# An expert stream's first chunks, one early router flag, and a moved quarter: where two places, a count and a subtraction go

## The edit

It has four parts. (1) `low_quarter` of the events with half 1 of the head chunks 2 to 7 (12 of them) is issued on VectorE behind the sum of squares, and no longer ahead of it. (2) The nine places have another order. The first chunk of block 0 goes into the arena as soon as PE has turned the attention's outputs, the second into ring slot 1 when w_out's first half is split, the third into the arena when the last of the eight products of the projections is done, the fourth into ring slot 0 when the second half of w_out is split. (3) Block 1's expert is told by a flag (has expert 0 at most one block?), which GpSimd writes from the count of blocks, and its loads don't wait for the table. (4) The router's temporaries move within the arena, and the first two loads of the second transformer block wait for the second and fourth chunk of the last expert block instead of the first and second.

```diff
@@ -336,7 +336,8 @@
 
 EXTRA = 3
 PLACES = RING + EXTRA
-RING_ORDER = (1, 0, 4, 5, 2, 3)
+PLACE_ORDER = (6, 1, 7, 0, 4, 5, 2, 3, 8)
+EXTRA_AT = (9216, 5120, 13312)
 GROUP = 3
 GROUPED = 15
 MINBLK = S * TOPK // BLK
...
@@ -347,9 +348,9 @@
     return (RING * j + chunk) % PLACES
 
 
-def loads_before(slot):
-
-    return loads_into(slot, PRE_LOADS)
+def loads_before(place):
+
+    return loads_into(PLACE_ORDER[place], PRE_LOADS) if PLACE_ORDER[place] < RING else 0
 
 
 def program(nc, t, out):
...
@@ -481,13 +482,13 @@
         o_turned, oT_ready, merged_ready = map(sem, ("o_turned", "oT_ready", "merged_ready"))
         v_step, a_step, p_step = sem("vector_step"), sem("scalar_step"), sem("pool_step")
         out_sent = sem("out_sent")
-        (r_logits, r_onehot, r_counts, r_ranks, r_blocks, r_starts, r_flags, r_table, r_exp, r_sums,
+        (r_logits, r_onehot, r_counts, r_second, r_blocks, r_starts, r_flags, r_table, r_exp, r_sums,
          r_weights) = map(
-            sem, ("router_logits", "router_onehot", "router_counts", "router_ranks", "router_blocks",
+            sem, ("router_logits", "router_onehot", "router_counts", "router_second_block", "router_blocks",
                   "router_starts", "router_flags", "router_table", "router_exp", "router_exp_sums", "router_weights"))
         used = [sem(f"moe_used{i}") for i in range(RING)]
         extra_in = [sem(f"moe_extra_in{i}") for i in range(EXTRA)]
-        place_in = [loaded[s] for s in RING_ORDER] + extra_in
+        place_in = [loaded[s] if s < RING else extra_in[s - RING] for s in PLACE_ORDER]
         (raw_bias_in, bias_split, down_in, g_ready,
          g_turned, g_evac, hot_step, hot_shifted, m_hot, m_biased) = map(sem, (
              "raw_bias_in", "bias_split", "down_bias_in", "gate_sums_ready", "gate_sums_turned", "gate_sums_evac",
...
@@ -514,8 +515,8 @@
                 return ap.rearrange("p (a b c) -> p a b c", b=shape[1], c=shape[2])
             return ap
 
-        extra = [arena[:, 5120 + SLOT * i:5120 + SLOT * (i + 1)] for i in range(EXTRA)]
-        places = [ring[:, s, :] for s in RING_ORDER] + extra
+        extra = [arena[:, at:at + SLOT] for at in EXTRA_AT]
+        places = [ring[:, s, :] if s < RING else extra[s - RING] for s in PLACE_ORDER]
         h2n = area(0, NT, D)
         xe_rows = rows[:, 1280:1792]
         gate_c, up_c, sig, act_e = area(2048, 512), area(2560, 512), area(3072, 512), area(17408, 512)
...
@@ -671,9 +673,6 @@
                 load(c, w_in3[:, :, at:at + n])
             for b in range(2):
                 load(PROJ_LOAD + b, projs[b])
-            for n in range(2):
-                load(OUT_LOAD + n, w_out3[:, :, n * 512:(n + 1) * 512])
-
 
             def expert_weights(e, c):
 
...
@@ -687,20 +686,29 @@
                 for c in range(RING):
                     if c >= EXTRA:
                         sync.wait_ge(used[c - EXTRA], b)
-                    elif place_of(j, c) < RING:
+                    elif b > 1:
                         sync.wait_ge(used[c + EXTRA], b - 1)
                     expert_chunk(place_of(j, c), e, c)
 
-            for c in range(RING):
-                if c < 2:
-                    sync.wait_ge(pre_split, quarters_done(OUT_LOAD + c, 3))
-                else:
-                    sync.wait_ge(gemm_ready, G_OUT + c // 2 * 2)
+            load(OUT_LOAD, w_out3[:, :, 0:512])
+            sync.wait_ge(o_turned, 4)
+            expert_chunk(0, 0, 0)
+            load(OUT_LOAD + 1, w_out3[:, :, 512:1024])
+            sync.wait_ge(pre_split, quarters_done(OUT_LOAD, 3))
+            expert_chunk(1, 0, 1)
+            sync.wait_ge(gemm_ready, G_PROJ + 8)
+            expert_chunk(2, 0, 2)
+            sync.wait_ge(pre_split, quarters_done(OUT_LOAD + 1, 3))
+            expert_chunk(3, 0, 3)
+            sync.wait_ge(gemm_ready, G_OUT + 2)
+            for c in (4, 5):
                 expert_chunk(c, 0, c)
+            sync.wait_ge(gemm_ready, G_OUT + 4)
+            sync.wait_ge(r_second, 1)
+            grouped_block(1, 1, sync.value_load(tab[0:1, 56:57], min_val=0, max_val=1))
             sync.wait_ge(r_table, 1)
             blocks = sync.value_load(tab[0:1, 48:49], min_val=MINBLK, max_val=MAXBLK)
-            for b in range(1, GROUP):
-                grouped_block(b, b, sync.value_load(tab[0:1, b:b + 1], min_val=0, max_val=NE - 1))
+            grouped_block(2, 2, sync.value_load(tab[0:1, 2:3], min_val=0, max_val=NE - 1))
             with sync.Fori(GROUP, GROUPED, GROUP) as first:
                 for j in range(GROUP):
                     e = sync.value_load(tab[0:1, bass.ds(first + j, 1)], min_val=0, max_val=NE - 1)
...
@@ -785,6 +793,10 @@
             row_scales(3)
             pool.wait_ge(r_logits, 2)
             pool.memset(weightsT, 0.0).then_inc(m_gtsb, 1)
+            pool.wait_ge(r_blocks, 1)
+            i = step.on(pool.tensor_scalar(second_f[0:1], blocks_e[0:1], 1.5, None, ALU.is_lt))
+            pool.wait_ge(p_step, i)
+            pool.tensor_copy(tab[0:1, 56:57], second_f[0:1]).then_inc(r_second, 1)
 
             def power(c, n, mult, add, done):
 
...
@@ -2068,7 +2080,9 @@
             inverted = {}
             m = 0
             for event in TIMELINE:
-                if event[0] == "half":
+                behind_sums = (event[0] == "half" and event[3] == 1 and event[1] > 1 and
+                               event[1] in HEAD_CHUNKS)
+                if event[0] == "half" and not behind_sums:
                     for load, q in quarter_at(*event[1:]):
                         low_quarter(load, q)
                 if event[0] == "half" and event[3] == 1:
...
@@ -2085,6 +2099,9 @@
                             sumsq[:, at:at + nh],
                             squares[:, m % 2, 0:n].rearrange("p (h e) -> p h e", e=HD), AX,
                             ALU.add).then_inc(heads_summed, 1)
+                        if behind_sums:
+                            for load, q in quarter_at(*event[1:]):
+                                low_quarter(load, q)
                         dve.wait_ge(heads_scale, m + 1)
                         v3 = lambda ap: ap.rearrange("p (h e) -> p h e", e=HD)
                         x3 = v3(scaled[:, 0:n])
...
@@ -2294,7 +2311,7 @@
             after(n)
             n = step.on(dve.tensor_reduce(blocks_e[0:NE, :], flags[0:NE, 0:4], AX, ALU.add))
             after(n)
-            dve.tensor_scalar(blocks_e[0:1, :], blocks_e[0:1, :], 1.0, None, ALU.max)\
+            dve.tensor_scalar(blocks_e[0:2, :], blocks_e[0:2, :], 1.0, None, ALU.max)\
                 .then_inc(r_blocks, 1)
             after(gate_weights)
             n = step.on(dve.tensor_tensor(
...
@@ -2559,8 +2576,7 @@
                     first_left(n)
             copy_left(3)
 
-            for place in range(len(RAW_SLOTS), RING):
-                dve.wait_ge(used[expert_chunk_in(place)], blocks)
+            dve.wait_ge(used[5], blocks)
             for z in range(4):
                 read_out(dve, G_Z + z)
 
...
```

More of the change, by code:

```diff
@@ L446, in program @@
         merged = area(0, NT, D)
-        part = area(5120, 512)
+        part = area(3584, 512)
         xT = area(6144, KD, S)
@@ L531, in program @@
         gate_sumT, gate_sum = spot(1728, NT, P), spot(1984, NT, NE)
[L532 to L539, removed]
+        logits, top_v, top_f = area(3584, NT, NE), area(3648, NT, 8), area(3664, NT, 8)
+        onehot = area(3680, NT, TOPK, NE)
+        chosen, rank = area(3936, NT, NE), area(4000, NT, NE)
+        picked = area(4608, NT, TOPK, NE)
+        blocks_e, over = spot(1696, 1), area(4872, 4)
+        flags = area(4880, 64)
+        ex, exsum = area(4944, NT, TOPK), area(4952, NT)
+        table_f = area(4960, 64)
+        second_f = spot(1704, 1)
         loaded2 = [sem(f"loaded_second{i}") for i in range(len(RAW_SLOTS))]
@@ L636, in expert_chunk_in @@
         def expert_chunk_in(place):
-            return RING_ORDER.index(place)
+            return PLACE_ORDER.index(place)
         def everyone(name, at, n):
@@ L1027, in _ @@
             pe.matmul(ps[:, 2, NE:2 * NE], tris, chosen[:, 1, :], start=False, stop=True)\
-                .then_inc(r_ranks, 1)
+                .then_inc(r_counts, 1)
             pe.wait_ge(r_blocks, 1)
@@ L1098, in grouped_weights @@
                 lap = (RING * j + c) // PLACES
-                laps = lap + 1 + (loads_before(RING_ORDER[place]) if place < RING else 0)
+                laps = lap + 1 + loads_before(place)
                 pe.wait_ge(place_in[place], 32 * g + 16 * laps)
@@ L1103, in late_weights @@
             def late_weights(b, c):
-                laps = loads_before(RING_ORDER[c]) + 2 * GROUPED // GROUP - GROUPED + 1
+                laps = loads_before(c) + 2 * GROUPED // GROUP - GROUPED + 1
                 pe.wait_ge(place_in[c], 16 * b + 16 * laps)
@@ L2305, in _ @@
                 .then_inc(g_ready, 1)
-            dve.wait_ge(r_ranks, 1)
+            dve.wait_ge(r_counts, 2)
```

## The computation

```python
h = rmsnorm(x, norm_mix_g)
proj = h @ w_in                       # 1024 x 7424, in chunks of 512 columns
qg = partial_rope(rmsnorm(q, qn), pos)   # a norm per head of 64, for q and k
...
o_a, o_b = attention branches
merged = gates0 * (o_a @ w_proj_a) + gates1 * (o_b @ w_proj_b)
x = x + merged @ w_out
h2 = rmsnorm(x, norm_ffn_g)
logits = h2 @ w_router + b_router
topv, idx = lax.top_k(logits, 4)      # experts of each row
...                                   # rows grouped by expert into blocks
gu = xblk @ w_gate_up[e] + b_gate_up[e]      # 1024 x 2048: 8 MB
y = act(gu) @ w_down[e] + b_down[e]          # 1024 x 1024: 4 MB
...
x = second_block(x + ff, ...)
```

## Where the time went without the edit

| what | value |
|---|---|
| time, median of 3 runs | 2007.58 us (2006.33 to 2007.79) |
| the profiled execution: its time, its span | 2009.44 us, 2007.6 us |
| PE busy, DVE busy, ACT busy, POOL busy | 95%, 46%, 28%, 4% |
| first and last slices of 50 us: DMA | 251, 142, 157 GB/s ... 92 GB/s |
| slices from 351 to 1254 us: DMA | 419 to 428 GB/s |
| mean granted TensorE clock | 0.992 |
| w_gate_up chunks into the ring, issue to landing | 25.5 us median, x108 |
| w_in chunks, issue to landing | 8.2 us median, x14 |

### One profiled run, no edit

How to read it: one execution, slowest core, us unless ns; L and a number is a source line. 1 busy time by engine, 2 the same in 40 slices (tenths; PEclk the granted TensorE clock), 3 DMA queues, 4 the chain that set the end, 5 groups by cost and what they waited for, 6 DMA issues and landing times.

```text
span 2007.6 us, 24986 instructions
## 1 busy us (share of the span) xinstructions
PE 1906.2 (95%) x9972; PEld 1139.2 (57%) x9972; DVE 916.8 (46%) x1614; ACT 554.3 (28%) x825; POOL 81.1 (4%) x116
## 2 busy tenths in 40 slices
PE   7989999999999999999999999999999999999998
PEld 5767787333333233323323333687788887878886
DVE  5664556333333233223323323465656545556554
ACT  3444352111111111011111111222334434555442
POOL 1210000000000000000000000010320000000000
PEclk9999999999999999999999999999999999999999
DMA  7442228999999999999999999432226455445552
GB/s 251 142 157 84 95 98 319 423 426 428 428 428 428 427 428 428 427 427 428 428 428 428 428 427 428 187 140 99 100 77 222 155 207 184 150 152 195 182 180 92
DMA packets 106457, 560.30 MB, mean 279 GB/s; under 512 B 5904, under 2 KB 11280, under 8 KB 81808
## 3 DMA queue, kind: packets, MB, share of 16 engines
q1 hardware_dynamic: 102528, 551.61, 68.4%
q10 hardware_dynamic: 3856, 7.67, 1.2%
HBM read 558.21 MB, written 1.05 MB: 279 GB/s over the span
## 4 chain that ended last, share of the span: by engine, by line
PE 57%; DMA 28%; DVE 8%; ACT 3%; issue 3%; POOL 2%; SPq 0%; ACTq 0%; POOLq 0%; DVEq 0%
DMA ring<-in_w_gate_up_dram 25%; PE ps L1124 10%; PE ps L835 9%; PE ps L836 9%; PE ps L837 9%; PE ps L1148 4%; PE ps L1224 3%; DMA arena<-in_w_gate_up_dram 2%; DVE split_w L2029 2%; PE ps L1232 1%; PE ps L1063 1%; PE ps L895 1%; PE ps L1075 1%; POOL small L774 1%; PE ps L1349 1%
## 5 line engine op out<-in xcount | busy, mean ns | idle before, releaser
L1124 PE MATMUL ps<-ring,arena 128*64 128x512 f32 x1728 | 386.1, 596 | 40.6 <-DMA ring<-in_w_gate_up_dram 40.2
L1124 PEld LDWEIGHTS ps<-ring,arena 128*64 128x64 f32 x1728 | 118.0, 137 | 294.3 <-issue 212.8
L2411 DVE TENSOR_SCALAR arena<-ps 128x512 f32<-128x512 f32 x32 | 22.1, 691 | 545.5 <-PE ps L1124 545.5
L1988 DVE TENSOR_TENSOR split_w<-ring,split_w 128x1024 fp32r<-128x1024 f32 (+2 forms) x176 | 203.8, 1204 | 82.2 <-ACT split_w L1782 81.6
L835 PE MATMUL ps<-split_w,act_parts 128*128 128x512 f32 (+1 forms) x544 | 209.7, 386 | 2.0 <-issue 1.0
L837 PE MATMUL ps<-split_w,act_parts 128*128 128x512 f32 (+1 forms) x544 | 205.7, 378 | 0.0
L836 PE MATMUL ps<-split_w,act_parts 128*128 128x512 f32 (+1 forms) x544 | 205.2, 377 | 0.0
L1782 ACT ACTIVATE split_w<-ring 128x1024 fp32r<-128x1024 f32 (+2 forms) x176 | 171.7, 1032 | 110.1 <-PE ps L837 110.1
L1148 PE MATMUL ps<-ring,arena 128*64 128x512 f32 x864 | 191.4, 595 | 0.0
L1724 ACT ACTIVATE arena<-arena 128x512 f32<-128x512 f32 x32 | 20.2, 630 | 483.2 <-DVE arena L2411 483.2
L1148 PEld LDWEIGHTS ps<-ring,arena 128*64 128x64 f32 x864 | 59.8, 137 | 112.3 <-issue 112.3
(11 more groups left out here) (337 smaller groups left out, 2562.1 us busy)
## 6 DMA issues: line engine op xcount, KB each, us to landing
ring<-in_w_gate_up_dram SPq DMA_DIRECT2D x108, 2048.0 KB, 25.5
ring<-in_w_down_dram SPq DMA_DIRECT2D x54, 2048.0 KB, 22.9
ring<-in_f_w_dram SPq DMA_DIRECT2D x28, 2048.0 KB, 8.0
arena<-in_w_gate_up_dram SPq DMA_DIRECT2D x20, 2048.0 KB, 28.8
ring<-in_w_in_dram SPq DMA_DIRECT2D x14, 2048.0 KB, 8.2
arena<-in_w_down_dram SPq DMA_DIRECT2D x10, 2048.0 KB, 32.8
ring<-in_a_w_in_dram SPq DMA_DIRECT2D x8, 2048.0 KB, 7.9
ring<-in_b_w_qkv_dram SPq DMA_DIRECT2D x6, 2048.0 KB, 8.2
```

The source lines that it names most:

```text
L1124: mm = pe.matmul(ps[half, bank, :], xeT[:, 2 * c + j, :], w[:, j, col:col + 512], start=False, stop=(c == 3 and j == 1), skip_group_check= ...
L1988: dve.tensor_tensor(part_place(load, 1, k, n)[:, s_, :], raw_place(load, k, n)[:, s_, :], part_place(load, 0, k, n)[:, s_, :], ALU.subtract)\
L2411: dve.tensor_scalar(gate_c, ps[:, 1, :], 7.0, None, ALU.min).then_inc(m_clipped, 1)
```

## Timing with the edit

Run time stayed within half a per cent, down by 0.18%.

The changed kernel took 2003.04 us (median of 22 runs, 2000.68 to 2010.12) against 2007.74 us of the kernel before (22 runs, 2003.89 to 2010.96). The ratio is 0.9982, with a 95% interval from 0.9976 to 0.9989, which is a gain of 3.6 us with 2.2 and 4.8 us as its bounds; the two medians differ by 4.7 us. So the kernel is faster, by less than half of the 10.5 us that were forecast. The profiled executions have spans of 2000.2 and 2007.6 us.

What follows compares the result with a forecast made beforehand. VectorE's order pacing TensorE in the head stage and a gapless 428 GB/s DMA stream in the experts' stage were taken as bounds; 7.5 + 3.0 = 10.5 us less gave 1997 us, range 1992 to 2002.

Steps and rivals of the forecast that it cites:

- the quarter runs inside the wait for GpSimd: Head stage: one 1.18 us low quarter moves into VectorE's 2.12 us wait, cutting its cycle from 7.12 to about 5.9 us.
- TensorE's wait for the later quarter: Head stage, part of the slower case: TensorE also waits for the moved quarter; with slowed scales, 12 x 1.2 = 14 us lost.
- strongest way to the other side: Head stage: quarter slows GpSimd's scales by its whole length and TensorE waits too; 14 us lost, 2019 us; slower: chance 0.03.
- The step on TensorE's pace: Head stage: TensorE, 10.7% idle, then sets 6.36 us a unit; 0.76 us gained in some 10 of 12, about 7.5 us.
- The experts' stage: Experts: block 1's first three loads pace the DMA stream and go out 3.2 us sooner; 3.0 us counted as gain.
- the earlier chunks of block 0: Experts' stage: they fill time in which the DMA stream wasn't the limit, so gain near nothing.
- One reading under it: Experts' stage: DMA engines are nearly idle before block 1's first three loads at 349.52 us, so these loads pace the stream.
- The later first loads of the second transformer block: Second transformer block's start: these loads queue behind expert chunks anyway, so their effect is nothing.

## Looking back

### Why the prediction was wrong in size and right in direction

The sign held, and so did both places where the gain was looked for. The size did not: 1997 us (1992 to 2002) was forecast and 2003.04 us measured, 4.7 us less than before instead of 10.5 us. The forecast gave a chance of 0.93 to a gain of over 0.2%. The medians put it at 0.23% and the ratio at 0.18%, so even that is not clear. The main cause: GpSimd, for whose result VectorE was waiting, is held up while VectorE does the work moved into that wait, so that each head unit won 0.24 us and not 0.76 us.

**The step that failed: the quarter runs inside the wait for GpSimd.** The forecast put VectorE's low quarter of 1.2 us into the 2.1 us in which it waited for GpSimd's head scales, took the whole length off VectorE's cycle in a head unit (one chunk's sums, scales and rotation for one tile of rows), and let TensorE set the pace at 6.36 us a unit, a gain of 7.5 us. The wait didn't stay still. While VectorE subtracts two SBUF tensors, GpSimd is held up: its first small operation, which adds a constant to the sums, went from 0.24 to 1.14 us. Of the quarter's 1.22 us only about 0.24 us is hidden, and the unit goes from 7.12 to 6.88 us. The traces have the sum over the stage: the last twelve powers of GpSimd (its second operation, which raises the sums to -0.5) start from 47.75 to 126.15 us in the kernel before, 78.40 us, and from 46.78 to 122.59 us in the changed one, 75.81 us. That is 2.6 us, not 7.5 us. With the moved quarter as the only change the kernel took 2004.75 us, 2.4 us less than the 2007.16 us of the kernel before, run beside it.

That this is the main cause, and not TensorE's wait for the later quarter, was shown in three ways. With the quarter held until GpSimd's first operation was done, that operation had its 0.24 us again, and the power behind it grew from 1.67 to 2.70 us, with units of 7.01 us and a time of 2004.55 us: the delay follows the quarter. With other VectorE instructions in its place, GpSimd's operation took 0.24 us beside a copy out of PSUM and 0.61 us beside a subtraction of two SBUF tensors of the same 0.68 us; the copy lengthened the unit by 0.07 us and the subtraction by 0.44 us. Both write SBUF, so it is VectorE's reads of SBUF that matter. With GpSimd taken out of the unit (its scales made on VectorE, without the square root), and the quarter where the change puts it, units took 6.03 us and the kernel 1988.05 us, with TensorE busy 55.63 us of 56: the later quarter doesn't keep TensorE waiting, and it was GpSimd's part that kept the units at 6.88 us. The Trainium skill, SBUF — State Buffer, section Summary: rules for kernel authors, states that where VectorE has two SBUF inputs and the GpSimd operation reads SBUF, the second one to issue is fully blocked until the first finishes. The trace agrees: GpSimd's operation started 0.17 us behind a quarter of 1.22 us and ended 0.09 us after it.

**The trace of before could have told it.** The quarter was never beside GpSimd in the head stage, but the same kinds of operation met elsewhere in that trace. From its timeline, near 1511 us:

```profile
1509.98 2.36 DVE L1988 TENSOR_TENSOR split_w<-ring,split_w 128x1024 fp32r<-128x1024 f32 x2
...
1511.31 1.08 POOL L791 TENSOR_SCALAR small<-small 128x1 f32<-128x1 f32 x1 [10.98 <-ACT arena L1831]
```

An operation on one element per partition lasts 1.08 us beside two such subtractions; the same line takes 0.19 us at its shortest. The forecast did name as its strongest way to the other side that the quarter "slows them by its whole length", but priced it at 14 us lost, since TensorE would wait for the later quarter as well. The first half of it came true, nearly: 0.90 us of 1.22 us. The second did not. VectorE does the same work in another order, GpSimd's delay takes back most of what the move wins and no more, and the change is a small gain.

**The step on TensorE's pace was right in kind and too high.** The forecast took a unit to cost TensorE 6.36 us, from its busy share of 50.03 us in 56. Without GpSimd in the unit it took 6.03 us. There the same work shows as 5.99 us of busy time (55.63 of 56 us), where the kernel before shows 6.36 us: a busy share taken while an engine also waits overstated what it needs, here by 0.37 us. Why is not shown. Besides the units, 3.3 us were won between the last unit and the first load of w_out, at the start of attention, where the granted clock stayed at 1.00 from 130 to 135 us (0.92 in the kernel before, 0.52 in the changed one), and 1.4 us ahead of the twelve units. So taking GpSimd out was worth 15 us more than the change, where 5 to 7 us were expected.

**The experts' stage: right in kind, a little over-sized.** The forecast expected the loads of block 1 to go out 3.2 us sooner and 3.0 us of it to last. With the new places and the flag, but the quarter where it was, they gave 2.5 us by the trace (from w_out's first load to the last chunk 969.3 us instead of 971.8 us) and 2.6 us by the median (2004.60 us). From the start of the count of blocks to the first load it is 1.84 us instead of 5.27 us; from its end, where the forecast counted from and had 1.9 us, it is 1.70 us. From the first w_out load to the first of these loads it is 62.2 us instead of 65.6 us, 3.4 us less, of which 2.5 us last; where the other 0.9 us go is open. When the flag had to wait for the table the stretch was 971.9 us: the earlier chunks of block 0 are worth nothing by themselves, as forecast. One reading under it was off: the forecast called the DMA engines nearly idle before 349.52 us, but in the kernel before they moved block 0's last chunks at 413 GB/s from 340 to 345 us and another 1.2 MB after that, and were idle only for the last 2 us or so (an estimate: 1.2 MB at 428 GB/s end near 348 us). The new places had that work done before 340 us, so the flag may owe a part of its gain to them; the flag alone was not run. In the changed kernel's own profile only 1.6 us of the 2.5 us are left, since the four filler matmuls ahead of the count took 3.54 us there instead of 1.96 us, at a granted clock of 0.81 from 340 to 345 us instead of 1.00. Which executions meet this wasn't settled; it showed too with the quarter moved alone (3.05 us), and not with places and flag alone (1.96 us).

**The bookkeeping.** 2.6 us from the head units and 2.5 us from the flag make 5.1 us; 4.7 us were measured. By the ratios it is 3.6 us for the whole change, 3.0 us for the quarter and 2.4 us for places and flag, each with an interval of 3 to 4 us, so a difference of half a microsecond between such sums says nothing. In this pair of profiles the granted clock at the start of attention (0.52 and 0.79 against 0.92 and 0.74 in the windows from 130 and 135 us) goes with 1.4 us given back between the last head unit and the first w_out load (159.2 us against 157.8 us). It need not: with the same short units it was 157.4 us where the quarter was the only change, and 157.9 us where the flag waited for the table. The later first loads of the second transformer block cost nothing that shows.

### What to carry to other kernels

Work put into an engine's wait is free only if the engine it waits for can go on meanwhile: before moving VectorE work beside GpSimd, ask what each reads, and look in the trace for a place where the two already overlap and compare the short operation's least and greatest duration there. A VectorE copy out of PSUM was nearly free beside GpSimd here (0.07 us of its 0.68 us); a subtraction with two SBUF inputs was not (0.44 us of 0.68 us). And where a stage waits 2 us a unit for two tiny operations of another engine, look at removing the wait itself: without GpSimd the kernel took 15 us less, and filling the wait brought 2.4 us. The 15 us are a bound, since that kernel left the square root out; what VectorE would need for it was not measured.

### What the runs showed of the hardware

- GpSimd is held up while VectorE subtracts one SBUF tensor from another: 0.24 us became 1.14 us beside 1.22 us, and 0.61 us beside 0.68 us; 1.67 us became 2.70 us beside 1.23 us. Each time VectorE had started first, by 0.04 to 0.17 us, and was not slowed.
- A VectorE copy from SBUF to SBUF stops it too: 0.34 us beside a copy of 0.42 us. A copy out of PSUM of 0.68 us, which writes SBUF, left it at 0.24 us. The Trainium skill, GPSIMD Engine Reference, section Specifications, names two cases of contention with VectorE: two SBUF inputs and a 2-port performance mode. The subtraction's rows agree with the first; the copy from SBUF took 0.42 us where the one out of PSUM took 0.68 us, which would fit the second, but no row names its mode.
- A stopped small operation ended 0.09 to 0.10 us after VectorE's and not a full 0.24 us after it, so a part of its own time passes while it is held up (0.14 to 0.15 us of 0.24 us).
- TensorE's granted clock mostly fell after TensorE had waited at the start of attention: in the kernel before it was busy 2.02 us of the 5 us from 130 us on, and the clock was 0.74 in the next 5 us, a mean between the levels of 1.2 and 2.4 GHz. It did not fall where there were no such waits (1.00, busy 4.97 us of 5, with GpSimd out of the unit), and not always where there were: with the quarter as the only change TensorE was busy 2.57 us of those 5 us, and the clock stayed at 1.00 in that window and the next three.
